# The imaginary half of the S5 rotations moved from VectorE to GpSimd in a one-layer hybrid block

### Which function is being tuned?

```python
def s5_branch(u, lam_re, lam_im, log_dt, b_re, b_im, c_re, c_im, d_skip, w_glu):
    uf = u.astype(f32).reshape(bsz, seq, SSM_GROUPS, SSM_GROUP)      # 32 groups of 16
    a_bar = jnp.exp(lam * dt)                                        # 32 x 64 complex states
    b_bar = ((a_bar - 1.0) / lam)[..., None] * lax.complex(b_re, b_im)
    bu = jnp.einsum('gph,bsgh->bsgp', b_bar, uf.astype(jnp.complex64))
    _, states = lax.associative_scan(combine, (a_full, bu), axis=1)  # x[t] = a_bar x[t-1] + bu[t]
    y = jnp.real(jnp.einsum('ghp,bsgp->bsgh', c, states)) + d_skip * uf
    y = jax.nn.gelu(y.reshape(bsz, seq, SSM_WIDTH))
    val, gate = jnp.split(y @ w_glu, 2, axis=-1)
    return val * jax.nn.sigmoid(gate)

# in reference(): two gates are further columns of the input projection
merged = jax.nn.sigmoid(g_a) * y_a + jax.nn.sigmoid(g_b) * y_b
h = h + merged @ w_out[l]
```

### What does the change do?

In each of the 16 steps six of the twelve 128x512 multiplications and additions of the two rotations, those that make the imaginary halves `rin[:, 1, :]` and `rout[:, 1, :]`, go from VectorE to GpSimd. GpSimd gets a loop of four steps in each chunk, with a semaphore of its own (`prot_done`) for `rin`; the second scan, still on VectorE, waits for it. The load of the next chunk's `bc` now stands behind these four steps in GpSimd's order. VectorE's wait ahead of building a table is looser by one step for `k` > 0, and a wait on `out_i_done` stands ahead of the scans.

```diff
--- before.py
+++ after.py
@@ -64,7 +64,7 @@
 HALF_PI = (1.5703125, 4.837512969970703125e-4, 7.54978995489188216e-8)
 NEG_BIG = -3.0e38
 
-S5_STEPS, ML_STEPS, PK_STEPS, PICK_STEPS = 180, 14, 67, 64
+S5_STEPS, ML_STEPS, PK_STEPS, PICK_STEPS = 164, 14, 67, 64
 
 
 def build(nc, a, out_d):
@@ -252,7 +252,7 @@
         if_done, ge_sem, gates_done, gates_out = sem("if_done"), sem("ge_sem"), sem("gates_done"), sem("gates_out")
         coef_done, chunk_done, bc_in = sem("coef_done"), sem("chunk_done"), sem("bc_in")
         bu_done, bus_done, tab_done, rot_done = sem("bu_done"), sem("bus_done"), sem("tab_done"), sem("rot_done")
-        scan_done, out_r_done, out_i_done = sem("scan_done"), sem("out_r_done"), sem("out_i_done")
+        prot_done, scan_done, out_r_done, out_i_done = sem("prot_done"), sem("scan_done"), sem("out_r_done"), sem("out_i_done")
         cm_done, yp_done, yg_done, yhi_done, ylo_done = sem("cm_done"), sem("yp_done"), sem("yg_done"), sem("yhi_done"), sem("ylo_done")
         sg_done, ya_done = sem("sg_done"), sem("ya_done")
         sa_in, ya_out = [sem("sa_in0"), sem("sa_in1")], [sem("ya_out0"), sem("ya_out1")]
@@ -396,6 +396,25 @@
                 pool.tensor_copy(rc[:, 0:4], cw[:, 0, :].rearrange("p (c k) -> p c k", c=4)[:, c, :])
                 pool.tensor_copy(rc[:, 4:5], vec[:, V_DSKIP:V_DSKIP + SC].rearrange("p (c k) -> p c k", k=1)[:, c, :])\
                     .then_inc(chunk_done, 1)
+                for k in range(4):
+
+                    pool.wait_ge(bus_done, 8 * c + 2 * k + 2)
+                    pool.wait_ge(tab_done, 4 * c + k + 1)
+                    pool.tensor_tensor(ptmp[:, 0, :], bus[:, 1, :], tab[:, k % 2, 0, :], ALU.mult).then_inc(pool_step, 1)
+                    pool.tensor_tensor(ptmp[:, 1, :], bus[:, 0, :], tab[:, k % 2, 1, :], ALU.mult).then_inc(pool_step, 1)
+                    pool.wait_ge(pool_step, 2 + 16 * c + 4 * k + 2)
+
+                    pool.wait_ge(scan_done, 8 * c + 2 * k)
+                    pool.tensor_tensor(rin[:, 1, :], ptmp[:, 0, :], ptmp[:, 1, :], ALU.subtract).then_inc(prot_done, 1)
+
+                    pool.wait_ge(prot_done, 4 * c + k + 1)
+                    pool.wait_ge(scan_done, 8 * c + 2 * k + 2)
+                    pool.tensor_tensor(ptmp[:, 0, :], wst[:, 0, :], tab[:, k % 2, 1, :], ALU.mult).then_inc(pool_step, 1)
+                    pool.tensor_tensor(ptmp[:, 1, :], wst[:, 1, :], tab[:, k % 2, 0, :], ALU.mult).then_inc(pool_step, 1)
+                    pool.wait_ge(pool_step, 2 + 16 * c + 4 * k + 4)
+
+                    pool.wait_ge(cm_done, 4 * c + k)
+                    pool.tensor_tensor(rout[:, 1, :], ptmp[:, 0, :], ptmp[:, 1, :], ALU.add).then_inc(out_i_done, 1)
 
                 pool.wait_ge(bu_done, 8 * c + 8)
                 pool.dma_start(bc[:], a["b_tab"][c + 1]).then_inc(bc_in, 16)
@@ -726,7 +745,8 @@
                         act.wait_ge(bu_done, 8 * c + 2 * k + r + 1)
                         if r == 0:
 
-                            act.wait_ge(rot_done, 8 * c + 2 * k)
+                            act.wait_ge(prot_done, 4 * c + k)
+                            act.wait_ge(rot_done, 4 * c + k)
                         act.activation(bus[:, r, :], sb_[r][:], ACT.Copy).then_inc(bus_done, 1)
                     spilled(m, 1, ACT.Sigmoid)
                 act.wait_ge(yp_done, c + 1)
@@ -1279,8 +1299,7 @@
                     m = U_GA // 2 + 4 * c + k
                     next_lo(m, 0)
 
-                    dve.wait_ge(out_r_done, 4 * c + k)
-                    dve.wait_ge(out_i_done, 4 * c + k)
+                    dve.wait_ge(out_i_done, 4 * c + k - 1 if k else 4 * c)
                     tc_, ts_ = tab[:, k % 2, 0, :], tab[:, k % 2, 1, :]
                     one(dve.memset(tc_[:, 0:1], 1.0), wait=False)
                     one(dve.memset(ts_[:, 0:1], 0.0))
@@ -1301,27 +1320,22 @@
 
                     dve.wait_ge(bus_done, 8 * c + 2 * k + 2)
                     one(dve.tensor_tensor(dtmp[:, 0, :], bus[:, 0, :], tc_, ALU.mult), wait=False)
-                    one(dve.tensor_tensor(dtmp[:, 1, :], bus[:, 1, :], ts_, ALU.mult), wait=False)
-                    one(dve.tensor_tensor(ptmp[:, 0, :], bus[:, 1, :], tc_, ALU.mult), wait=False)
-                    one(dve.tensor_tensor(ptmp[:, 1, :], bus[:, 0, :], ts_, ALU.mult))
+                    one(dve.tensor_tensor(dtmp[:, 1, :], bus[:, 1, :], ts_, ALU.mult))
                     dve.tensor_tensor(rin[:, 0, :], dtmp[:, 0, :], dtmp[:, 1, :], ALU.add).then_inc(rot_done, 1)
-                    dve.tensor_tensor(rin[:, 1, :], ptmp[:, 0, :], ptmp[:, 1, :], ALU.subtract).then_inc(rot_done, 1)
-
+                    dve.wait_ge(rot_done, 4 * c + k + 1)
+
+                    dve.wait_ge(out_i_done, 4 * c + k)
                     rb = rc[:, k:k + 1].to_broadcast([P, T])
-                    for r in range(2):
-                        dve.wait_ge(rot_done, 8 * c + 2 * k + r + 1)
-                        dve.tensor_tensor_scan(wst[:, r, :], rb, rin[:, r, :], 0.0, ALU.mult, ALU.add)\
-                            .then_inc(scan_done, 1)
+                    dve.tensor_tensor_scan(wst[:, 0, :], rb, rin[:, 0, :], 0.0, ALU.mult, ALU.add).then_inc(scan_done, 1)
+                    dve.wait_ge(prot_done, 4 * c + k + 1)
+                    dve.tensor_tensor_scan(wst[:, 1, :], rb, rin[:, 1, :], 0.0, ALU.mult, ALU.add).then_inc(scan_done, 1)
                     next_lo(m, 1)
 
                     dve.wait_ge(scan_done, 8 * c + 2 * k + 2)
                     one(dve.tensor_tensor(dtmp[:, 0, :], wst[:, 0, :], tc_, ALU.mult), wait=False)
-                    one(dve.tensor_tensor(dtmp[:, 1, :], wst[:, 1, :], ts_, ALU.mult), wait=False)
-                    one(dve.tensor_tensor(ptmp[:, 0, :], wst[:, 0, :], ts_, ALU.mult), wait=False)
-                    one(dve.tensor_tensor(ptmp[:, 1, :], wst[:, 1, :], tc_, ALU.mult))
+                    one(dve.tensor_tensor(dtmp[:, 1, :], wst[:, 1, :], ts_, ALU.mult))
                     dve.wait_ge(cm_done, 4 * c + k)
                     dve.tensor_tensor(rout[:, 0, :], dtmp[:, 0, :], dtmp[:, 1, :], ALU.subtract).then_inc(out_r_done, 1)
-                    dve.tensor_tensor(rout[:, 1, :], ptmp[:, 0, :], ptmp[:, 1, :], ALU.add).then_inc(out_i_done, 1)
 
                 dve.wait_ge(out_r_done, 4 * c + 4)
                 dve.wait_ge(cm_done, 4 * c + 4)
```

### What does the profiler show before the change?

The page is one execution under the profiler, slowest core; times in us unless marked ns, Lnnn a source line. Parts: engine busy times, 40 slices in busy tenths (PEclk is TensorE's granted clock), DMA queues, the critical chain, the costliest instruction groups (busy, mean ns, idle before and its releaser), DMA issues.

```text
span 4210.0 us, 54629 instructions
## 1 busy us (share of the span) xinstructions
PE 4041.5 (96%) x19189; PEld 3463.0 (82%) x19189; DVE 2487.1 (59%) x3700; ACT 1236.2 (29%) x1296; POOL 921.7 (22%) x639
## 2 busy tenths in 40 slices
PE   7999999997799999999999999999989999999997
PEld 4877777675578778888888888888889999999996
DVE  5535888646552464545566665222237878888884
ACT  3333222233332322222333332222222222222232
POOL 1000000142211145454200000000014443444432
PEclk9999999999899999999999999999999999999998
DMA  3433222542253345545677777766767878888882
GB/s 122 152 133 112 101 101 101 181 167 73 84 193 122 132 157 173 175 156 184 225 241 241 242 241 278 253 216 218 224 222 262 328 301 331 298 321 304 307 327 109
DMA packets 232025, 853.06 MB, mean 203 GB/s; under 512 B 21976, under 2 KB 60392, under 8 KB 164000
## 3 DMA queue, kind: packets, MB, share of 16 engines
q1 hardware_dynamic: 96432, 454.07, 29.7%
q10 hardware_dynamic: 95808, 207.64, 15.9%
q0 software_dynamic: 39728, 190.67, 12.7%
HBM read 759.99 MB, written 226.52 MB: 234 GB/s over the span
## 4 chain that ended last, share of the span: by engine, by line
PE 55%; DVE 4%; DMA 3%; issue 2%; ACT 1%; POOL 0%; DVEq 0%; SPq 0%; ACTq 0%; POOLq 0%
PE mm L1777 12%; PE mm L1778 12%; PE mm L1779 12%; DMA raw<-stream 3%; PE pv L1777 3%; PE pv L1778 3%; PE pv L1779 3%; PE sc L1779 1%; PE sc L1778 1%; PE sc L1777 1%; DVE wlo L1044 1%; DVE acc L1703 1%; PE dn L1778 1%; PE st L1778 1%; PE st L1777 1%
## 5 line engine op out<-in xcount | busy, mean ns | idle before, releaser
L1044 DVE TENSOR_TENSOR wlo<-raw,whi 128x2048 fp32r<-128x2048 f32 x331 | 760.4, 2298 | 797.6 <-ACT whi L636 785.8
L636 ACT ACTIVATE whi<-raw 128x2048 fp32r<-128x2048 f32 x380 | 727.5, 1915 | 502.8 <-issue 207.2
L1777 PE MATMUL mm<-t_hi,whi 128*128 128x512 f32 x2048 | 800.8, 391 | 7.5 <-DVE t_lo L1508 3.9
L1778 PE MATMUL mm<-t_lo,whi 128*128 128x512 f32 x2048 | 798.7, 390 | 0.0
L1779 PE MATMUL mm<-t_hi,wlo 128*128 128x512 f32 x2048 | 798.2, 390 | 0.0
L1777 PEld LDWEIGHTS mm<-t_hi,whi 128*128 128x128 f32 x2048 | 385.1, 188 | 90.3 <-DVE t_lo L1508 8.1
L1779 PEld LDWEIGHTS mm<-t_hi,wlo 128*128 128x128 f32 x2048 | 384.9, 188 | 80.6
L1778 PEld LDWEIGHTS mm<-t_lo,whi 128*128 128x128 f32 x2048 | 385.2, 188 | 77.5
L1777 PE MATMUL mm<-hn_hi,whi 128*128 128x512 f32 x960 | 380.0, 396 | 33.7 <-DVE hn_lo L1080 19.2
L1778 PE MATMUL mm<-hn_lo,whi 128*128 128x512 f32 x960 | 376.1, 392 | 0.0
L1779 PE MATMUL mm<-hn_hi,wlo 128*128 128x512 f32 x960 | 375.8, 391 | 0.0
(11 more groups left out here) (403 smaller groups left out, 7306.3 us busy)
## 6 DMA issues: line engine op xcount, KB each, us to landing
raw<-stream SPq DMA_DIRECT2D x380, 1024.0 KB
ev_d<-stream ACTq DMA_DIRECT2D x128, 1024.0 KB, 6.1
up_d<-sgl ACTq DMA_DIRECT2D x128, 256.0 KB, 2.1
g_d<-gst ACTq DMA_DIRECT2D x12, 2048.0 KB, 11.5
gg<-g_d SPq DMA_DIRECT2D x15, 1536.0 KB
gl<-up_d SPq DMA_DIRECT2D x120, 192.0 KB
spill<-stage ACTq DMA_DIRECT2D x56, 256.0 KB, 2.0
xc_d<-xcs POOLq DMA_DIRECT2D x12, 512.0 KB, 5.7
```

What stands on the lines that cost most here:

```text
L636: act.activation(whi[:, k, :], raw[:, k, :], ACT.Copy).then_inc(hi_done, 1)
L1044: dve.tensor_tensor(wlo[:, k, :], raw[:, k, :], whi[:, k, :].bitcast(F32), ALU.subtract)\
L1777: pe.matmul(out, lh, rh, start=start, stop=False)
L1778: pe.matmul(out, lh, rl, start=False, stop=False)
```

### What were the times without the change?

| what | us |
|---|---|
| time, median of 3 runs | 4212.06 (4211.52 to 4214.54) |
| the profiled execution's own time; its span | 4211.52; 4210.0 |
| TensorE busy over the span | 4041.5 (96%) |
| VectorE busy | 2487.1 (59%) |
| GpSimd busy | 921.7 (22%) |
| S5 stage | about 392 to 806 |
| one step of it, from 446 to 472: TensorE busy, VectorE busy, GpSimd busy | 26.00, 22.17, 0.00 |
| a chunk of it, from 499 to 604: TensorE busy, VectorE busy, GpSimd busy | 103.11, 89.53, 2.22 |

### What was expected?

TensorE was taken to bound the S5 stage: 4.1 us of rout waits and about 1 us of wlo waits go, the last chunk's 1.0 is lost again, about 4 us off. Forecast 4208 us, 8 times in 10 between 4201 and 4215.

### Faster or slower?

New time over old: 1.0061, so slower.

The changed kernel takes 4237.0 us (median of 4 runs, 4236.3 to 4242.0) against 4212.6 before: the ratio is 1.0061, with a 95% interval from 1.0049 to 1.0074. Over all 17 recorded runs of the changed kernel the median is 4238.1 us. It is slower by about 24 us, and the prediction had it at 4208 us. The profiled execution took 4232.35 us, less than each of the other 16 (4234.3 to 4246.5).

A forecast was written before the change was run, and what follows sets the result against it.

The forecast's parts named there:

- TensorE bounds the stage: S5 stage: TensorE busy 26.00 us per step, VectorE 22.17; the 3.6 us leaving VectorE mostly hidden, only TensorE's waits winnable.
- The real half takes about 2 us on VectorE, GpSimd's half 4.2 us beside it: First rotation: VectorE about 2 us plus 1.2 scan, GpSimd some 4.2; second scan ends near 5.5 us instead of 6.0.
- The second half on GpSimd takes 4.2 us behind the scans: Second rotation: GpSimd 4.2 us for its half, while VectorE needs 2.3 for the weight split and 1.9 for its half.
- the 9.8 us that I had reckoned for a step: From a step's first rotation to whole rout: near 9.8 us instead of 12.0, 2 us earlier.
- Waits of 4.1 us for `rout` go, and 1 us of those for `wlo`: TensorE's S5 waits: all 4.1 us for rout at chunk ends vanish, and about 1 of 2.6 us for wlo.
- the sum: Gains in TensorE's rout and wlo waits, less the last chunk's 1.0 us: about 4 us off, 4208 us.
- A shift at the stage's end is partly lost in the later wait for `vt`: Behind the S5 stage: the last chunk's 1.0 us gain is lost again waiting for vt, which follows a DMA.
- The way to slower: GpSimd needs 2.3 us per operation beside busy VectorE, not 1.3 to 1.6; rout 3 us late; about 4228 us; slower 0.11.

### Why was the prediction wrong?

**The cause.** GpSimd's two-input operations and VectorE's operations with two SBUF inputs take turns, so the half that was moved runs not beside the half that stayed but between its operations. In a step with both, VectorE's operations went from 0.69 to 1.66-1.80 us, GpSimd's from 1.3 to 1.6-1.75 us, and one of GpSimd's, behind a 2.27 us weight split, to 3.2 us. The step from the first rotation to the last `rout` took 14.9 us instead of 12.0. Of the six operations that each engine has in a step: with GpSimd's six cut to one column the kernel took 4208.6 us (0.9981 of the kernel before), with VectorE's six cut it took 4213.7 (0.9993); with both in full it is 4237.0 (1.0061). With VectorE reading one operand of its first rotation from PSUM, both engines ran that rotation at full speed, 0.69 and 1.30 us, and the kernel was at 1.0018: it is VectorE's second SBUF operand that counts. With the second rotation wholly back on VectorE the step took 13.4 us and the kernel was at 1.0030.

The Trainium skill, "SBUF — State Buffer", section "Who interferes with whom", says that VectorE's second SBUF input comes through a read interface that it shares with GpSimd. The Trainium skill, "SBUF — State Buffer", section "Summary: rules for kernel authors", says that of a VectorE instruction with two SBUF inputs and a GpSimd instruction that reads SBUF the one that issues second is blocked until the first has finished. The trace agrees: GpSimd's product, started at 448.00 us, ends at 449.30, and VectorE's, started at 448.04, ends at 449.84, which is 0.54 us later.

**Step by step:**

- *TensorE bounds the stage, and only its waits are to be won.* Right: in the steps within a chunk it is busy 26.00 of 26 us before and after, and all of the loss lies at the chunk ends and behind the late first steps.
- *The real half takes about 2 us on VectorE, GpSimd's half 4.2 us beside it.* This step failed. It took the durations of each engine from stretches where the other was idle and laid them side by side. Measured, the six operations ran one behind the other and took 5.2 us (448.04 to 453.25): 1.30 us for the first, then by turns 0.54 to 0.56 for VectorE's and about 1.15 for GpSimd's. The prediction had the longer of the two halves, 4.2 us, and let a scan run beside it; no scan started before 453.28.
- *The second half on GpSimd takes 4.2 us behind the scans.* This failed as well: from GpSimd's start behind the scans to the last `rout` it was 7.2 us (455.76 to 462.91). Even with VectorE's rotations cut to one column GpSimd's half took 5.8 us (453.96 to 459.76), since the weight split and GpSimd's first product take turns too, and GpSimd's chain from the first rotation on was 11.9 us. So the 9.8 us that I had reckoned for a step were never to be had.
- *Waits of 4.1 us for `rout` go, and 1 us of those for `wlo`, the low part of the weights.* They became 18.3 and 6.6 us. At a chunk's end TensorE needs the real half of `rout` first; that half was ready 11.4 us after the step's first rotation before and 14.8 us after the change, which is most of what took the wait from 1.0 us to 4.7. The 14.2 and 4.0 us are two thirds of the stage's 27.5.
- *What was not in the sum:* the clock. TensorE idles 4.7 us at a chunk's end, the granted clock in the 12 us about it is 0.72 instead of 1.00, and the two pairs of small matmuls behind the wait (488.7 to 492.1 us) run at a granted clock of 0.50, which is 1.2 GHz instead of 2.4: a pair that took 1.04 us takes 1.91. Over the stage TensorE is busy 9.4 us longer for the same work: a third of the loss.
- *A shift at the stage's end is partly lost in the later wait for `vt`.* Right in kind: of 27.5 us at the stage's end 24.9 are left behind the GLU stage.
- *The way to slower:* GpSimd needing 2.3 us for an operation beside a busy VectorE, 4228 us, chance 0.11. The kernel did get slower, but that this way had the direction right was in part luck: it took GpSimd's operations to slow down and left VectorE's as they were. Five of GpSimd's six grew by about a third at most (1.30 to 1.75 us), VectorE's became 2.4 to 2.6 times as long (1.66 to 1.80 us instead of 0.69), and the measured time lies 9 us above that 4228.

The trace of the kernel before held a hint. GpSimd's product of 1.296 us came 0.2 us behind VectorE's last operation, so its duration was that of GpSimd alone; but one weight split of the GLU stage, started on VectorE at 821.30 us while a product of GpSimd ran until 821.63, took 2.47 us instead of 2.29. The price was to be looked for in such overlaps, not in GpSimd's mean.

What stays open: how the 5 us between the profiled execution (4232 us) and the median of the runs (4237 us) come about. In the profiled one the shift falls from 25 to 21 us in the last stage, far behind the change; no run looked into it.

### What carries over to other kernels?

Moving part of an elementwise chain from VectorE to GpSimd was no gain here, where both halves ran at the same time on pairs of SBUF tensors: their times add, 0.55 and 1.15 us by turns. Before such a move, look at what VectorE does in the stretch in which GpSimd would work, scans and weight splits included, and reckon with the sum; an operand that is in PSUM already can stay there: with VectorE's first rotation reading one from PSUM both engines ran it at full speed, 0.69 and 1.30 us, though with the second rotation as it was the kernel was still 0.2% slower than before the change (1.0018). And on a stage bound by TensorE, a wait that grows can cost more than itself: here 18.2 us of further waits went with 9.4 us of slower matmuls.

### What did the runs show of the hardware that I had not expected?

- The turns go operation by operation: in each the late one waits until the other's instruction is through, and then needs 0.54 to 0.56 (VectorE) or 1.15 us (GpSimd) to its own end.
- A scan with a broadcast first operand takes part as well: with VectorE's first rotation reading PSUM, the scan beside GpSimd's product took 1.71 us instead of 1.21 before the change.
- With GpSimd's operations cut to one column, its product that started during a weight split (451.70 to 453.97 us) took 2.09 us (451.93 to 454.02): it ended just behind the split, so nearly all of it was waiting and not work.
